# 128 unused bytes between the high and the low weight buffers

## The diff under test

An unused tile of 32 float32 (128 bytes on every partition) is allocated between the `w_hi` buffers and the `raw` and `w_lo` buffers. The distance from `w_hi[b]` to `w_lo[b]` becomes 25,088 bytes, 49 times 512. `hf` and all the overlaid tiles, which are allocated later, move by 128 bytes too. No instruction changes.

```diff
         w_hi = [sb(f"w_hi{b}", [P, PIECE + SHIFT], F32R) for b in range(RING)]
+        sb("phase", [P, 2 * SHIFT])
         landing = overlay([(f"raw{b}", [P, PIECE + SHIFT], F32) for b in range(RING)])
         raw = [landing[f"raw{b}"] for b in range(RING)]
         w_lo = [sb(f"w_lo{b}", [P, PIECE + SHIFT], F32R) for b in range(RING)]
```

## What the kernel has to compute

```python
h = rmsnorm(x, pre_norm_g[l])
proj = h @ w_in[l]                      # 1024 x 9408
...
merged = (sigmoid(g_a) * (y_a @ w_proj_a[l]) + sigmoid(g_b) * (y_b @ w_proj_b[l])
          + sigmoid(g_c) * (y_c @ w_proj_c[l]))
x = x + rmsnorm(merged @ w_out[l], post_norm_g[l])
...
u = h @ w_up                            # second block, 1024 x 5632
u = sum(conv_w[j] * up[:, j:j + S] for j in range(3)) + conv_b
a, g = u[..., :D_FF], u[..., D_FF:]
return (silu(g) * a) @ w_down
```

## The kernel as it stood

| what | value |
| --- | --- |
| median of 3 runs | 1482.29 us (1480.97 to 1482.8) |
| the profiled execution, its own time | 1483.7 us |
| its span in the profile | 1481.9 us |
| PE busy | 1437.0 us, 9283 matmuls |
| PEld busy | 1292.4 us |
| DVE busy | 1055.7 us, of it 520.5 the subtracts into `w_lo` |
| ACT busy | 871.8 us, of it 450.8 the casts into `w_hi` |
| DVE idle before subtracts, until the cast | 236.6 us |
| the chain that ended last | PE 82%, DVE 8%, ACT 5%, DMA 2%, issue 2% |

### One profiled run, no edit

One profiled execution on the slowest core, in us unless ns is written; L12 is line 12 of the kernel. 1 busy time (PEld: TensorE's weight loads), 2 busy tenths in 40 slices (PEclk: granted clock), 3 DMA queues, 4 the chain that ended last, 5 costly groups with the idle time before them and its releaser, 6 DMA issues.

```text
span 1481.9 us, 23062 instructions
## 1 busy us (share of the span) xinstructions
PE 1437.0 (97%) x9283; PEld 1292.4 (87%) x9283; DVE 1055.7 (71%) x1601; ACT 871.8 (59%) x1522; POOL 85.2 (6%) x138
## 2 busy tenths in 40 slices
PE   8999999999999999999999999999999999999997
PEld 8988999788789989897887789998799888999886
DVE  7736669886666456698876778884676645888746
ACT  7464766564454657575644656664674543766645
POOL 9100000007000000000000000000000000000000
PEclk9999999999999999999999999999999989999999
DMA  8614476556556244765665446665535003666553
GB/s 256 187 47 150 132 225 196 173 186 198 191 144 173 76 144 120 214 186 175 193 220 184 157 132 215 207 205 187 170 103 159 29 1 106 206 186 188 190 178 114
DMA packets 189210, 240.98 MB, mean 163 GB/s; under 512 B 19086, under 2 KB 133954, under 8 KB 189104
## 3 DMA queue, kind: packets, MB, share of 16 engines
q1 hardware_dynamic: 183232, 228.66, 50.7%
q0 software_dynamic: 5776, 10.82, 2.4%
q10 hardware_dynamic: 96, 0.03, 0.0%
HBM read 238.42 MB, written 1.05 MB: 162 GB/s over the span
## 4 chain that ended last, share of the span: by engine, by line
PE 82%; DVE 8%; ACT 5%; DMA 2%; issue 2%; SPq 0%; DVEq 0%
PE bank L620 24%; PE bank L623 23%; PE bank L624 23%; DVE w_lo L1874 2%; PE bank L837 2%; PE bank L1216 2%; ACT w_hi L1321 1%; DMA raw<-in_w_in 1%; ACT T L1815 1%; DMA raw<-in_mla_w_ukv 1%; DMA raw<-in_w_out 1%; DVE rec L1998 1%; PE bank L1173 1%; PE bank L1130 1%; PE bank L1202 1%
## 5 line engine op out<-in xcount | busy, mean ns | idle before, releaser
L1874 DVE TENSOR_TENSOR w_lo<-raw,w_hi 128x1024 fp32r<-128x1024 f32 (+2 forms) x452 | 520.5, 1172 | 240.3 <-ACT w_hi L1321 236.6
L1321 ACT CAST w_hi<-raw 128x1024 fp32r<-128x1024 f32 (+2 forms) x452 | 450.8, 1008 | 271.5 <-DMA raw<-in_w_in 113.4
L620 PE MATMUL bank<-h_hi,w_hi 128*128 128x256 f32 (+1 forms) x1640 | 458.3, 279 | 9.5 <-issue 4.4
L623 PE MATMUL bank<-h_lo,w_hi 128*128 128x256 f32 (+1 forms) x1640 | 455.4, 278 | 0.0
L624 PE MATMUL bank<-h_hi,w_lo 128*128 128x256 f32 (+1 forms) x1640 | 454.7, 277 | 0.0
L620 PEld LDWEIGHTS bank<-h_hi,w_hi 128*128 128x128 f32 (+1 forms) x1640 | 307.9, 188 | 14.2 <-issue 12.0
L623 PEld LDWEIGHTS bank<-h_lo,w_hi 128*128 128x128 f32 (+1 forms) x1640 | 308.0, 188 | 0.1
L624 PEld LDWEIGHTS bank<-h_hi,w_lo 128*128 128x128 f32 (+1 forms) x1640 | 307.9, 188 | 0.0
L620 PE MATMUL bank<-w_hi,h_hi 128*128 128x512 f32 (+1 forms) x464 | 178.5, 385 | 2.7 <-DVE h_lo L1910 1.7
L623 PE MATMUL bank<-w_lo,h_hi 128*128 128x512 f32 (+1 forms) x464 | 176.7, 381 | 0.0
L624 PE MATMUL bank<-w_hi,h_lo 128*128 128x512 f32 (+1 forms) x464 | 176.6, 381 | 0.0
(11 more groups left out here) (366 smaller groups left out, 2133.3 us busy)
## 6 DMA issues: line engine op xcount, KB each, us to landing
raw<-in_w_in SPq DMA_DIRECT2D x160, 512.0 KB, 3.8
raw<-in_ffn_up SPq DMA_DIRECT2D x88, 512.0 KB, 3.7
raw<-in_ffn_down SPq DMA_DIRECT2D x40, 512.0 KB, 4.5
raw<-in_w_proj_a SPq DMA_DIRECT2D x16, 512.0 KB, 3.5
raw<-in_w_proj_b SPq DMA_DIRECT2D x16, 512.0 KB, 3.6
raw<-in_w_proj_c SPq DMA_DIRECT2D x16, 512.0 KB, 3.8
raw<-in_w_out SPq DMA_DIRECT2D x16, 512.0 KB, 3.6
raw<-in_ple_gate SPq DMA_DIRECT2D x16, 512.0 KB, 4.5
```

Of the source, the lines that this page charges most:

```text
L620: first = pe.matmul(out_, lh, rh, start=start, stop=False)
L623: pe.matmul(out_, lh, rl, start=False, stop=False)
L1321: act.copy(weights(w_hi, slot, b, size), weights(raw, slot, b, size)).then_inc(sems["hi_done"], 1)
L1874: dve.tensor_tensor(weights(w_lo, slot, b, size), weights(raw, slot, b, size), weights(w_hi, slot, b, size).bitcast(F32), ALU.subtract).th ...
```

## Measured

The kernel now needs 0.56% more time.

In seven runs beside seven of the kernel before, the median went from 1480.97 to 1487.93 us, and the ratio estimated from all the runs is 1.0056 (95% interval 1.0035 to 1.0077; the two medians alone give 1.0047): slower. A second measurement of the same change, 12 runs beside 23, gave 1486.40 against 1481.34 us, an estimated ratio of 1.0038 (1.0015 to 1.0060). The two differ, in all likelihood, for a reason that matters for the reading. The mean granted TensorE clock of an execution of the kernel before varied from 0.985 to 0.997, and it was low in the first seven runs of the change (mean 0.9883, against 0.9901 in the 77 runs of the kernel before whose clock is on record; for the seven beside the first measurement it is not).

A forecast was written before the change was run, and what follows sets the result against it. TensorE was taken to bound the kernel, busy 1437.0 of 1481.9 us. The terms summed to zero, nothing on the path getting shorter or longer; the forecast was 1482.3 us, range 1477 to 1488 us.

The forecast's parts named there:

- No instruction changes, so only addresses can act.: Whole kernel: no instruction added or removed, so only an access's address or the distance between two operands could change the time.
- The ring buffers already lie at different addresses: Ring buffers, differing modulo 512: subtract 1224 ns median, 1228 at most; low-part product 276 and 283; no address dependence to win.
- Operands at distance 0 look neither better nor worse: VectorE: multiplication 0.42 us for 256 columns, subtract 1.23 us for 1024; the difference, 1.05 ns per column, means one rate.
- TensorE starts a product every 0.11 to 0.12 us: TensorE products: starts 0.11 to 0.12 us apart for high and low part alike, so nothing gets shorter or longer.
- The strongest way to slower: Low-part loads delay TensorE: 7 ns on some 2,300 products, 16 us, to 1498 us; slower by over 0.2%: chance 0.19.

## Afterwards

### Why the prediction was wrong

I predicted 1482.3 us, within 0.2% of before, on the ground that no access depends on its address. The time, 1487.93 us, lies in my range of 1477 to 1488 by luck, 0.07 us inside its end; it moved, by 0.56% in the first measurement and 0.38% in the second.

The main cause is TensorE's pace. Where 256 activation columns stream over 128 loaded weight columns, the products start either 113.3 ns apart or about 118, and the 128 bytes raised the number of slow steps (116 ns and more from start to start, waits left out) from 592 to 1787 of some 4840, in a second profile to 2101. Step by step that is 4.7 us (second profile: 6.2), less 1.2 us (1.3) won in products of another shape; at equal granted clock the runs are 4 to 5 us slower. With the raw and low buffers moved alone there were 1608 slow steps and +4.4 us, with the later tiles moved alone 649 and +1.5 us, which the count does not explain. With a gap of 64 bytes in place of 128 there were 4325 and +10.9 us, with a gap of 256 bytes 290 and +0.7 us.

What the change alters is not how often the slow pace begins but how long it lasts. It begins 60 times before and 46 times after, mostly within two steps of a longer step, of 135 ns or more, as a wait of TensorE makes it (36 and 32 times). Before, 51 of the 60 stretches ended within 12 steps; after, 25 of the 46 lasted longer, 46 to 143 steps. (A stretch here is an unbroken row of slow steps; a wait or a fast step ends it.) The lengths tell where it ends: the nine long stretches before have 46 to 50 steps, the 25 after 46 to 47, 89 to 95 or 143, so nearly once, twice or three times the 48 products of two neighbouring pieces. The pace falls back near the place where TensorE goes on to the next two pieces, or at a wait; before it did so at the first such place, after the change ten stretches ran past it.

Point by point:

- *No instruction changes, so only addresses can act.* Right.
- *The ring buffers already lie at different addresses, and the low-part products take 276 ns in the median and 283 at most, so I see no address dependence to win.* This is the step that failed. The row for the products came from 35 us, from 870 us on, in which 297 of 302 steps were at the fast pace, and it is a poor witness anyway: after the change it reads 276 and 283 ns again with 95 of 299 steps slow. The kernel before has the slow pace too, and it depends on the buffer: 445 of its 592 slow steps are in the ring buffers 2 and 3, 60 in 0 and 1, 87 in 4 and 5. The same view of the kernel before, low-part products between 161.8 and 167 us:

```profile
L624 PE MATMUL bank<-h_hi,w_lo x15: 278/279/279, 161.9 to 166.9; 128*128 128x256 f32 x15
```

- *Operands at distance 0 look neither better nor worse, by a multiplication of 256 columns and a subtract of 1024 on VectorE.* Right for VectorE, though the comparison took for granted that both have the same fixed time: the subtract takes 1224 ns in the median and 1228 at most before and after.
- *TensorE starts a product every 0.11 to 0.12 us, whether it takes the high or the low part.* True and useless: at two decimals 113.3 and 117.7 ns look alike, and in the slow pace all three products of a group are slow, so comparing high with low shows nothing. Starts far apart would have shown it in the kernel before: 48 products took 5.44 us from 152.61 us on, and the 45 from 162.00 to 167.35 us took 5.35 us, 118.9 ns each. I also let the distance between the two buffers go as a cause because VectorE did not mind it; it was TensorE, which loads high, high and low in turn, that did.
- *The strongest way to slower: low parts that delay TensorE, 7 ns on some 2,300 low-part products, 16 us, 1498 us.* The right engine and the right operands, but the size was no measured delay: the starts are printed to 10 ns, and the low part is loaded for 1744 products (for 880 more it streams), not 2,300. What was measured is about 4.5 ns, on the high and low products alike, on 1200 to 1500 more of them.

The Trainium skill, "SBUF — State Buffer", section "Who interferes with whom", gives TensorE two independent read ports, one for the streaming operand and one for weight loads, and says: "PE and ACT never wait on anyone." The rule is about other engines, and no run here shows a product slowed by one; taken alone it names nothing by which the change could cost time. The runs show a cost all the same: with instructions and sizes alike, a pace of 113.3 or 118 ns depends on the addresses of the weights. The measurement decides; whether a port is behind it no run shows. The Trainium skill, "TensorE: Matmul & The Clock Gate", section "Back-to-back issue gap", has 262 cycles for 256 columns at the full clock, for an isolated matmul, which by my estimate is 109 ns at 2.4 GHz; these products do not reach it, with 113.3 ns at the fast pace.

### What to carry to other kernels

Where TensorE is the limit and one product follows the other without a wait, read its pace from starts far apart and over the whole kernel, buffer by buffer: a median or one window hides a second pace that holds for an eighth of the steps (592 of 4826 before), and a median hid one that held for a third. The address distance of buffers that TensorE loads in turn is a parameter to be measured like a tile size; here, between the high and the low buffer, 128 and 384 bytes modulo 512 were good and 0, 256 and 448 bad, worth up to 0.7% of the kernel at equal clock (10.9 us). And where the granted clock varies from run to run by some thousandths, compare runs at equal clock before a few microseconds are put down to a change.

### What the runs showed of the hardware that was not expected

- The two paces of one and the same kind of product, 113.3 ns and about 118 ns, both last: after the change a slow stretch went on for up to 143 products in the first profile and 191 in the second, over six and eight pieces. While it lasts, neither casts and subtracts nor transfers need run: in the kernel before, 23 of the 189 steps during which neither VectorE nor ScalarE was busy were slow, and 118 of the 546 without a transfer under way, against 592 of all 4826. What starts a stretch these counts do not tell.
- At the distances of 384 and 128 bytes from high to low buffer (modulo 512) the slow pace has a longer step of some 124 ns at every sixth product, and no stretch there ran over 98 steps; at 0 and 256 it is even, at 118 ns, and ran up to 239.
- Products of 512 weight columns over loaded activations react the other way: 230.9 ns from start to start in the mean before and at distance 128, 230.5 ns after the change and 230.4 ns at 256.
- The mean granted clock differs between executions of one kernel, from 0.985 to 0.997 before. Between the profiled executions it differs above all in a stretch of many small matmuls in the second block. The windows view of 1180 to 1225 us (PE busy with its matmuls, granted clock, DMA share, GB/s), after the change and at distance 128:

```profile
1180.00:1225.00 45.00, 41.80 (x209) 0.77 0.00 1
```

```profile
1180.00:1225.00 45.00, 42.46 (x304) 1.00 0.01 1
```

At a share of 0.77 a part of that stretch ran at 1.2 GHz and the rest at 2.4 GHz; at 1.00 all of it at 2.4 GHz. The kernel with the distance 128 had a profiled span of 1472.5 us mostly for this reason, 9.4 us under that of before; 1.7 us of the 9.4 are its fewer slow steps, 6.8 us lie in matmuls other than weight products. Over its 12 runs it was not faster, with a ratio of 1.0013 (0.9985 to 1.0042).
